# Decay exponentials of a DeltaNet core: biased cross terms, two row buffers, a new buffer layout, an earlier start for the first heads

**Trace summary.** The page is one execution under the profiler, slowest core; times in us unless marked ns, Lnnn a source line. Parts: engine busy times, 40 slices in busy tenths (PEclk is TensorE's granted clock), DMA queues, the critical chain, the costliest instruction groups (busy, mean ns, idle before and its releaser), DMA issues.

```text
span 3078.6 us, 38591 instructions
## 1 busy us (share of the span) xinstructions
PE 2871.2 (93%) x14244; PEld 2272.7 (74%) x14244; DVE 2188.6 (71%) x2273; ACT 1259.3 (41%) x1381; POOL 160.5 (5%) x303
## 2 busy tenths in 40 slices
PE   1799999998889989999999998999798999999998
PEld 1678888876665868888888887444677888888886
DVE  7599989886982858877778785099857565555555
ACT  2356644335872444333333333300345333333333
POOL 0011211122110000000000000000000000000000
PEclk8799999999999989999999998999899999999998
DMA  9877787666654949878788884444156655556663
GB/s 400 281 255 279 281 296 253 198 219 195 197 151 171 389 171 352 330 290 337 297 311 333 322 338 172 137 151 146 66 185 238 213 204 204 204 203 204 213 204 118
DMA packets 322176, 731.66 MB, mean 238 GB/s; under 512 B 48128, under 2 KB 64336, under 8 KB 293648
## 3 DMA queue, kind: packets, MB, share of 16 engines
q1 hardware_dynamic: 316256, 709.85, 65.1%
q0 software_dynamic: 5808, 20.35, 1.9%
HBM read 710.45 MB, written 19.69 MB: 237 GB/s over the span
## 4 chain that ended last, share of the span: by engine, by line
PE 82%; DVE 8%; ACT 4%; DMA 3%; issue 2%; DVEq 0%; SPq 0%; POOL 0%; ACTq 0%; POOLq 0%
PE psg L707 45%; PE psg L713 22%; PE psg L694 7%; DMA aring<-in_ada_w 2%; DVE wlo L1149 2%; PE psn L1002 1%; PE psn L734 1%; PE pst L684 1%; DVE cv L1373 1%; ACT dec L2008 1%; PE psn L1112 1%; DVE y L1668 1%; ACT rv L2048 1%; DVE aacc L1248 1%; PE psn L684 1%
## 5 line engine op out<-in xcount | busy, mean ns | idle before, releaser
L1792 ACT ACTIVATE whi<-wraw 128x2048 fp32r<-128x2048 f32 x400 | 766.3, 1916 | 1216.9 <-PE psg L713 1103.5
L1149 DVE TENSOR_TENSOR wlo<-wraw,whi 128x2048 fp32r<-128x2048 f32 x400 | 917.6, 2294 | 475.8 <-ACT whi L1792 473.7
L707 PE MATMUL psg<-whi,h_hi 128*128 128x512 f32 x2304 | 731.4, 399 | 23.1 <-DVE h_lo L1748 13.2
L707 PE MATMUL psg<-whi,h_lo 128*128 128x512 f32 x2304 | 720.1, 394 | 0.0
L713 PE MATMUL psg<-wlo,h_hi 128*128 128x512 f32 x2304 | 570.9, 390 | 7.8 <-DVE wlo L1149 7.8
L707 PEld LDWEIGHTS psg<-whi,h_hi 128*128 128x128 f32 x2304 | 435.3, 191 | 116.6 <-issue 25.7
L707 PEld LDWEIGHTS psg<-whi,h_lo 128*128 128x128 f32 x2304 | 439.7, 191 | 93.9
L713 PEld LDWEIGHTS psg<-wlo,h_hi 128*128 128x128 f32 x2304 | 432.7, 188 | 99.3 <-DVE wlo L1149 9.3
L1159 DVE SCALAR_TENSOR_TENSOR aacc<-aring,cond,aacc 128x2048 f32<-128x2048 f32 x150 | 351.8, 2345 | 6.2 <-DMA aring<-in_ada_w 6.0
L694 PE MATMUL psg<-wraw,aring 128*128 128x512 f32 x512 | 221.1, 592 | 0.0
L707 PE MATMUL psg<-whi,g_hi 128*128 128x512 f32 x704 | 219.5, 393 | 0.0
(11 more groups left out here) (270 smaller groups left out, 2338.3 us busy)
## 6 DMA issues: line engine op xcount, KB each, us to landing
aring<-in_ada_w SPq DMA_DIRECT2D x192, 1024.0 KB, 6.9
wraw<-in_ffn_in_w SPq DMA_DIRECT2D x176, 1024.0 KB, 6.5
wraw<-in_gdn_in_w SPq DMA_DIRECT2D x96, 1024.0 KB, 5.2
wraw<-in_ffn_out_w SPq DMA_DIRECT2D x88, 1024.0 KB, 5.2
wraw<-in_cf_pw_w SPq DMA_DIRECT2D x48, 1024.0 KB, 5.2
wraw<-in_gdn_out_w SPq DMA_DIRECT2D x32, 1024.0 KB, 9.1
wraw<-d_rr SPq DMA_DIRECT2D x15, 1024.0 KB, 5.1
x<-in_x SPq DMA_DIRECT2D x2, 2048.0 KB, 8.8
```

Of the source, the lines that this page charges most:

```text
L707: mm(ps[:, t, 0:width], a[:, kc, t * P:(t + 1) * P], wh, start=first and j + n == 0, stop=False)
L1149: tt(wlo[:, j % 2, :], wraw[:, j % 4, :], whi[:, j % 2, :].bitcast(F32), SUB).then_inc(w_lo, 1)
L1792: av(whi[:, j % 2, :], wraw[:, j % 4, :], ACT.Copy).then_inc(w_hi, 1)
```

**Starting point.**

| what | value |
|---|---|
| median of 3 timed runs | 3083.04 us (3077.22 to 3084.6) |
| the profiled execution, its own time | 3080.21 us |
| its span in the profile | 3078.6 us |
| mean granted TensorE clock, share of full | 0.966 |
| TensorE (PE) busy | 2871.2 us, 93% |
| VectorE (DVE) busy | 2188.6 us, 71% |
| ScalarE (ACT) busy | 1259.3 us, 41% |
| GpSimd (POOL) busy | 160.5 us, 5% |
| 800 to 940 us, in the core: PE / DVE / ACT busy | 120.09 / 111.42 / 101.02 of 140 us |
| 700 to 720 us, the last gate slice: PE / DVE / ACT busy | 15.78 / 4.32 / 6.07 of 20 us |

**Reference program.**

```python
def chunk_gated_delta_rule(q, k, v, g, beta):          # per head, and once more with time reversed
    g = jnp.cumsum(chunks(g), axis=-1)
    decay = jnp.exp(jnp.where(incl, g[..., :, None] - g[..., None, :], -jnp.inf))
    lower = jnp.where(strict, jnp.einsum('nbhid,nbhjd->nbhij', k_beta, k) * decay, 0.0)
    rhs = jnp.concatenate([v * beta[..., None], k_beta * jnp.exp(g)[..., None]], axis=-1)
    sol = lax.linalg.triangular_solve(eye + lower, rhs, left_side=True, lower=True)
    a_qk = jnp.einsum('nbhid,nbhjd->nbhij', q, k) * decay
    ...
def gated_deltanet(...):
    proj = h @ in_w                                     # q, k, v, the gate z, beta and the decays
    ...
    o = o_f + o_b
    o = rmsnorm(o, norm_w) * jax.nn.silu(z)
    return o.reshape(B, T, V_DIM) @ out_w
```

**Patch.** Four things change in the core. The cross block is no longer summed on VectorE (`ts`, add and minimum with 0) before one exponential of 128x384; instead ScalarE has one exponential over the two diagonal blocks (for the keys without 32 columns that nobody reads) and one of the raw row with the column as its bias. The rows have two buffers, `rr_even` and `rr_odd`, with a semaphore each, and a load waits for the query decays two heads before. Buffers are laid out anew: `inv_b` moves into a slot of `whi`, `dec` is two buffers, `exb` has two segments. At the start, rows, inverses and the memory fill of `inv_b` are ordered earlier and the first tile of `gdn_out` is loaded after them; ScalarE makes the decays of head 0 and the key decays of head 1 before it evacuates the last gate slice, and VectorE sums head 1 before head 0's products. Beside these, one small operation of the RMS norm moves from VectorE to GpSimd, and the loads of `gdn_out` tiles 1 and 2 change places near the end of the core.

```diff
@@ -117,6 +117,9 @@
 
         x = sb("x", [P, TT, D])
         wraw = sb("wraw", [P, 4, TILE])
+        core_st = ExitStack()
+        core_whi = sb("core_whi", [P, 2, 8, TT, P], at=core_st)
+        core_st.close()
         whi = sb("whi", [P, 2, TILE], F32R)
         wlo = sb("wlo", [P, 2, TILE], F32R)
         ident = sb("ident", [P, P])
...
@@ -188,25 +191,27 @@
 
         p2 = ExitStack()
         p2a = ExitStack()
-        inv_b = sb("inv_b", [P, 8, TT, P], at=p2a)
+        dec1 = sb("dec1", [P, 4, 2, 3, P], at=p2a)
         rv = sb("rv", [P, 2, 2, 4, P], at=p2a)
-        uu = sb("uu", [P, 2, 4, P], at=p2a)
         tri0 = sb("tri0", [P, 2, P], at=p2a)
-        sb("core_gap", [P, 2, P], at=p2a)
-        exb = sb("exb", [P, 2, 4, 2, 3, P], at=p2a)
+        exb = sb("exb", [P, 2, 4, 2, 2, P], at=p2a)
+        rr_even = sb("rr_even", [P, 8, T], at=p2a)
         qk = sb("qk", [P, 2, T], at=p2a)
         vt = sb("vt", [P, TT, 2, P], at=p2a)
         wtc = sb("wtc", [P, 2, TT, 64], at=p2a)[:, :, :, 0:32]
         yb2 = sb("yb2", [P, 2, TT, 64], at=p2a)
+        dec0 = sb("dec0", [P, 4, 2, 3, P], at=p2a)
+        uu = sb("uu", [P, 2, 4, P], at=p2a)
         zt = sb("zt", [P, TT, 2, P], at=p2a)
-        dec = sb("dec", [P, 2, 4, 2, 3, P], at=p2a)
         os = sb("os", [P, 4, P], at=p2a)
         osq = sb("osq", [P, 4, P], at=p2a)
         og = sb("og", [P, 4, P], at=p2a)
         oms = sb("oms", [P, 4, 4], at=p2a)
-
-        rr = wraw[:, (G_GO + 1) % 4, :].rearrange("p (c t) -> p c t", t=T)
-        rr0 = exb[:, 1].rearrange("p c k s m -> p (c k s m)")[:, 1024:3072].rearrange("p (c t) -> p c t", t=T)
+        sb("core_gap", [P, 9, T], at=p2a)
+
+        dec = (dec0, dec1)
+        rr_odd = wraw[:, (G_GO + 1) % 4, :].rearrange("p (c t) -> p c t", t=T)
+        inv_b = core_whi[:, G_GO % 2]
         inv_a, inv_c = (wraw[:, (G_GO + n) % 4, :].rearrange("p (s t m) -> p s t m", s=8, t=TT) for n in (2, 3))
         inv_of = tuple(h % 3 for h in range(HQ - 1)) + (1,)
...
@@ -214,6 +219,10 @@
         turned = tuple(a[:, 4:8] for a in inverse)
         inv_last = tuple(max((g for g in range(h) if inv_of[g] == inv_of[h]), default=None) for h in range(HQ))
         inv_at = tuple(128 * inv_of[:h + 1].count(inv_of[h]) for h in range(HQ))
+
+        def rows_of(h):
+
+            return rr_odd if h % 2 else rr_even
         oT = sb("oT", [P, HV, T], at=p2a)
         p2a.close()
...
@@ -508,8 +519,9 @@
                 sp.dma_start(qk[:, 0, :], d_qkn[ds(HQ + h, 1)].rearrange("a p t -> p (a t)")).then_inc(qk_land, 16)
                 sp.dma_start(qk[:, 1, :], d_qkn[ds(h, 1)].rearrange("a p t -> p (a t)")).then_inc(qk_land, 16)
 
-            def load_rr(h, to=rr):
-                sp.dma_start(to[:, :, :].rearrange('p c t -> p (c t)'), d_rr[ds(h, 1)].rearrange("a c t -> (a c t)").partition_broadcast(P)).then_inc(rr_land, 16)
+            def load_rr(h):
+                sp.dma_start(rows_of(h)[:, :, :].rearrange('p c t -> p (c t)'), d_rr[ds(h, 1)].rearrange("a c t -> (a c t)").partition_broadcast(P)
+                             ).then_inc(rr_land[h % 2], 16)
 
             def load_v(h):
...
@@ -531,13 +543,14 @@
             def core_loads(s):
 
                 if s + 2 < HQ:
-                    sp.wait_ge(ex_done, s + 2)
+                    sp.wait_ge(d1_done, s + 1)
                     load_rr(s + 2)
                 if s + 2 == HQ:
-                    sp.wait_ge(ex_done, HQ)
-                    go_raw(1)
                     sp.wait_ge(u1_done, 13)
                     go_raw(2)
+                if s + 1 == HQ:
+                    sp.wait_ge(d1_done, HQ)
+                    go_raw(1)
                 if s + 1 < HQ:
                     sp.wait_ge(rv_done, s + 1)
...
@@ -575,18 +588,19 @@
                     load_qk(0)
                     load_v(0)
                     sp.wait_ge(rr_out, 16 * 8)
-                    load_rr(0, rr0)
+                    load_rr(0)
             store_inv()
-            load_w(G_GO, G_GO % 4, rows4(gdn_out, 0, 0))
-            sp.wait_ge(c_init, C_CONST + 1)
-            sp.wait_ge(inv_out0, 48)
-            load_inv(0)
             sp.wait_ge(kq_done, 1)
             load_qk(1)
             sp.wait_ge(w_lo, G_GO - 2)
             load_rr(1)
+            sp.wait_ge(c_init, C_CONST + 1)
+            sp.wait_ge(inv_out0, 48)
+            load_inv(0)
             sp.wait_ge(c_init, C_CONST + 3)
+            sp.wait_ge(inv_out, 48)
             load_inv(1)
+            load_w(G_GO, G_GO % 4, rows4(gdn_out, 0, 0))
             for s in range(HQ + 1):
                 core_loads(s)
...
@@ -902,15 +916,13 @@
                     i.then_inc(done, 1)
 
                 if A:
-                    if s == 0:
-                        pe.wait_ge(ps_read, S_GO)
                     pe.wait_ge(inv_land[inv_of[s]], inv_at[s])
                     pe.wait_ge(la_done, s + 1)
...
@@ -952,6 +964,8 @@
                                 i = mm(ps_t[f, v, t, :], wtc[g, v, t, :], turned[s][g, slot_of(2 * d + v), t, g], start=True, stop=True)
                     i.then_inc(t_done, 1)
                 if M:
+                    if s == 0:
+                        pe.wait_ge(ps_read, S_GO)
                     pe.wait_ge(qk_land, 32 * (s + 2))
                     pe.wait_ge(aq_done, s + 1)
...
@@ -1414,17 +1428,13 @@
 
             def decay_sums(h, cs):
                 if cs[0] == 0:
-                    dve.wait_ge(rr_land, 16 * (h + 1))
+                    dve.wait_ge(rr_land[h % 2], 16 * (h // 2 + 1))
                     if h > 1:
                         dve.wait_ge(d1_done, h - 1)
                 for c in cs:
-                    for seg, t, kind, tj in ((0, 0, 0, 0), (2, 1, 0, 1), (1, 1 - c // 2, 1, c // 2)):
-                        to, row = exb[:, h % 2, c, :, seg, :], (rr if h else rr0)[:, 2 * c:2 * c + 2, t * P:(t + 1) * P]
-                        col = ncum[:, kind, tj, c, h:h + 1]
-                        if seg == 1:
-                            i = ts(to, row, col, 0.0, ADD, MIN)
-                        else:
-                            i = stt(to, row, col, tri0[:, c // 2:c // 2 + 1, :].broadcast_to([P, 2, P]), ADD, MIN)
+                    for t in range(TT):
+                        i = stt(exb[:, h % 2, c, :, t, :], rows_of(h)[:, 2 * c:2 * c + 2, t * P:(t + 1) * P], ncum[:, 0, t, c, h:h + 1],
+                                tri0[:, c // 2:c // 2 + 1, :].broadcast_to([P, 2, P]), ADD, MIN)
                 if cs[-1] == 3:
                     i.then_inc(ex_done, 1)
...
@@ -1462,11 +1472,13 @@
             def decayed(h, kind, done):
 
                 kqf = kqs if h else kq0
+                skip = 32 * (1 - kind)
                 for d in range(2):
                     n = 2 - 2 * d
-                    f = dec[:, h % 2, 2 * d:2 * d + 2, kind].rearrange("p c s m -> p c (s m)")
-                    for to, kq in ((f[:, :, d * P:(d + 2) * P], kqf[:, d, kind, :]),
-                                   (f[:, :, n * P:(n + 1) * P], kqf[:, 1 - d, kind, (1 - d) * P:(2 - d) * P])):
+                    lead, tail = (skip, 0) if d == 0 else (0, skip)
+                    f = dec[h % 2][:, 2 * d:2 * d + 2, kind].rearrange("p c s m -> p c (s m)")
+                    for to, kq in ((f[:, :, d * P + lead:(d + 2) * P - tail], kqf[:, d, kind, lead:2 * P - tail]),
+                                   (f[:, :, n * P + lead:(n + 1) * P - tail], kqf[:, 1 - d, kind, (1 - d) * P + lead:(2 - d) * P - tail])):
                         i = tt(to, to, kq.unsqueeze(1).broadcast_to(list(to.shape)), MUL)
                 i.then_inc(done, 1)
...
@@ -1484,11 +1496,11 @@
                 par, b, g = s % 2, s - 1, s - 2
                 M, A, B, C = s + 1 < HQ, s < HQ, 0 <= b < HQ, 0 <= g < HQ
 
-                if M:
+                if M and s:
                     decay_sums(s + 1, (0, 1))
                 if A and s:
                     queries(s)
-                if M:
+                if M and s:
                     decay_sums(s + 1, (2, 3))
                 if A:
                     dve.wait_ge(tn_done, s + 1)
@@ -1497,11 +1509,7 @@
                         i = nc.vector.tensor_copy(natural[s][rest, slot:slot + 2, :, lead], ps_tn[rest])
                     i.then_inc(tn_ok, 1)
                 if C:
-                    dve.wait_ge(osq_done, g + 1)
-                    ts(oms[:, 1, :], oms[:, 0, :], 1.0 / P, RMS_EPS, MUL, ADD).then_inc(oms_done, 1)
-                    dve.wait_ge(oms_done, 2 * g + 1)
-                    if g:
-                        dve.wait_ge(ors_done, 12 * g)
+                    dve.wait_ge(om_done, g + 1)
                     ts(oms[:, 2, :].bitcast(I32), oms[:, 1, :].bitcast(I32), -0.5, float(0x5f3759df), MUL, ADD
                        ).then_inc(oms_done, 1)
...
@@ -1528,12 +1536,12 @@
                     for n in range(4):
                         i = stt(og[:, n, :], os[:, n, :], oms[:, 2, n:n + 1], zt[:, n // 2, n % 2, :], MUL, MUL)
                     i.then_inc(og_done, 1)
```

(52 more changed lines are left out.)

**Outcome.** New time over old: 1.0049, so close to no change.

The changed kernel took 3097.29 us (median of 5 runs, 3092.08 to 3100.0) against 3081.41 us (5 runs, 3077.22 to 3084.6). The ratio is 1.0049, with a 95% interval of 1.0034 to 1.0065: slower by about 15 us, inside the forecast range and about twice the forecast shift. The two profiled executions lie 19.7 us apart (spans 3098.3 and 3078.6).

A forecast was written before the change was run, and what follows sets the result against it. The prediction took ScalarE's ring of 12.73 us a head to bound the core. Longer decays +18, start -8 and end -1 gave +9 us, taken as +7: 3090 us, range 3074 to 3102.

The forecast's parts named there:

- the gain at the start: Start of the core: head 1's first correction matmul at about 728 instead of 734.32, next output matmuls some 8 us earlier.
- what bounds the core: Core, 12.73 us a head: ScalarE runs nearly all of the ring between output matmuls; VectorE's work does not carry it.
- the price of the exponentials: ScalarE's decays in the core: keys 0.6 us more, queries 0.8 us more; 14 query and 13 key decays, about +18 us.
- shading the sum: Whole kernel: the sum of +9 us taken as +7, since the bias may cost less than the scale operand did.
- the end: End of the core: loading the last inverse behind one weight tile less may give 1 us.

**Why the prediction was right in its direction and half in its size.**

The main cause: the decays' new form lengthens ScalarE's part of the loop that every head goes round, from 12.73 to 14.00 us. With the old exponentials and sums put back, and everything else of the change kept, a head took 12.73 us again and the kernel 3073.85 us, ratio 0.9971 to the kernel before, where the changed kernel has 1.0049. The direction was no luck: the term that carries it was forecast at +18 us and measured at +16.5. The size was missed because the gain at the start, put at 8 us, was 0.4.

- **Right: what bounds the core.** The forecast read from the chain that ScalarE carries the loop and VectorE, though busier (111 against 101 us of 140), does not. Taking the cross sums off VectorE gained nothing: with ScalarE's four 384-column exponentials a kind, the kernel took 3074.52 us without those sums (and with the cross decays left out) and 3073.85 us with them.
- **Right: the price of the exponentials.** Forecast 0.6 and 0.8 us more a head for keys and queries, +18 us in all; measured 0.53 and 0.74, together 1.27 a head and 16.5 us over the 13 long periods. One more set of query decays, +0.7 us, lies in the last step. The cost was taken from instructions of the same sizes elsewhere in the loop: 0.30 us for 128 columns with a per-partition operand (measured 0.29), 0.26 for 192 columns (0.25), 0.31 for 256 (0.31). The Trainium skill, page "ScalarE: Activation LUTs", section "What ACT_TABLE_LOAD costs", gives 186 ns + 0.833 ns a column and about 93 ns for each per-partition operand, with 93 ns of overlap between neighbours; the traces agree (297 ns for 128 plain columns, 510 for 384, 387 with and 295 without the bias).
- **Wrong: shading the sum.** The sum was +9 and was shaded to +7 "since the bias may cost less than the scale operand did". It costs the same: with the bias left out a head took 13.26 us instead of 14.00, 0.74 us for eight operands.
- **Wrong, and the largest miss: the start.** The step that failed is "With both first decays, the rows and the inverses early, I place that matmul at about 728 ..., and the next output matmuls some 8 us earlier than now"; that matmul is head 1's first correction matmul. 728 is 14.2 us after the last eight gate matmuls start; it was 19.55 us, and the output matmuls gained 0.4 us instead of 8. Placing head 1's key decays ahead of the gate evacuation tied that evacuation, and the copy that TensorE waits for behind it, to the rows of head 1: they landed only 0.7 us before those gate matmuls started, and 3.25 us of sums, 2.3 us of decays and 1.28 us of table load stood in between. With the evacuation put first again the same stretch took 15.55 us; but there the rows landed 3.1 us ahead, and a kernel that kept the changed order, with rows 3.1 us ahead and the shorter 384-column exponentials, took 15.49. In both, the copy came 4.3 to 4.6 us after the gate matmuls started instead of 7.2. So what held the start is the evacuation tied to rows that come late. How much of the 4 us the order gives alone is not shown, and when the rows land differs from run to run (0.7 to 3.1 us ahead of the gate matmuls in the five profiles with this load order where it can be read). TensorE's clock, which the forecast left out, stayed low here as before (granted 0.75 from 720 to 740 us, before 0.70).
- **Too small: the end.** Loading the last inverse behind one weight tile less was put at 1 us. The last step takes 11.8 us where it took 14.9: 3.1 us, left of 3.8 us of lateness after the longer query decays took 0.7.
- **Missing: the clock.** Two periods of the changed kernel ran partly at 1.2 GHz, output matmuls 4.30 instead of 2.89 us, together about 3.0 us. The forecast had no term for it, and the kernel before, whose clock was full from 740 to 900 us, did not show it. It goes with the longer loop: the four profiles with a period of 12.73 or 13.26 us had no period with slow output matmuls, the four with 14.00 us one to three each. Why it falls at just those heads is not shown.

So +18 - 8 - 1 should have been +16.5 + 3.0 - 0.4 - 3.1 = +16.0 between the last gate slice and the first output tile, where the traces show +16.0; the medians differ by 15.9 us.

**What to carry to other kernels.**

Find the engine that carries the loop before moving work off the busiest one: here 23 us taken from VectorE bought nothing and 22 us given to ScalarE cost 16. On ScalarE count instructions and operands, not columns: splitting one exponential of 384 columns into 256 and 128 with a bias reads no more columns and takes 0.60 us instead of 0.41. And work moved ahead of an evacuation brings its inputs' lateness with it: move only what is surely there, and leave what waits for a load behind. Last, one profile of a start that hangs on a load is one draw: look at when the load landed before giving the gain to an edit.

**What the runs showed of the hardware that was not expected.**

- A loop that kept TensorE waiting a little longer came with a lowered clock now and then: at 14.00 us a head (TensorE busy 10.9 us of it) one to three periods in a profile lasted up to 15.6 us; at 13.26 and 12.73 us none. In the changed kernel's profile the clock fell five times, and only the two falls that met output matmuls lengthened a period.
- The same 1 MB row load took 4.9 to 7.07 us in five profiles where it was issued 8 us ahead of the last gate matmuls, and 15.67 us when issued 9 us earlier, while the stores of the inverses (11.6 us to landing, 1.8 MB the largest) were in flight and the DMA engines were busy throughout (share 0.99 to 1.00 from 697 to 705 us): the earlier issue brought it in only 0.8 us earlier.
- With the evacuation put first, the table load before it ran only when the wait for the gate matmuls had ended, with ScalarE idle for 4.78 us before it; it is not done ahead in idle time. It filled 1.28 us, and the next instruction started 0.02 us after it.
